# The low parts of the query and key weights, formed by VectorE instead of GpSimd, in an eight-core diffusion block

## The diff under test

Units 0 and 1 stay with GpSimd. VectorE forms the low parts of units 2 to 15: that of the next pair's query ahead of its work on the first key chunk, that of the next pair's key behind its work on the second. A new semaphore, `unit_lo`, counts them, and all who waited for those low parts wait for it.

```diff
+        def wait_unit_lo(eng, n):
+            if n < 2:
+                eng.wait_ge(w_lo, NWV + n + 1)
+            else:
+                eng.wait_ge(unit_lo, n - 1)
 ...
         def load_raw(eng, r):
             place, _, before = RAW_PLACE[r]
             if before is not None:
-                eng.wait_ge(w_lo, before + 1)
+                if before < NWV:
+                    eng.wait_ge(w_lo, before + 1)
+                else:
+                    wait_unit_lo(eng, before - NWV)
 ...
             def query(p):                       # TensorE
                 w = unit[2 * p % UNIT_SLOTS]
-                pe.wait_ge(w_lo, NWV + 2 * p + 1)
+                wait_unit_lo(pe, 2 * p)
 ...
             def key(p, c):                      # TensorE
-                pe.wait_ge(w_lo, NWV + 2 * p + 2)
+                wait_unit_lo(pe, 2 * p + 1)
 ...
+            def unit_low(n):                    # VectorE
+                dst, src = split_view(NWV + n, 1)
+                hi, _ = split_view(NWV + n, 0)
+                dve.wait_ge(w_hi, NWV + n + 1)
+                dve.tensor_tensor(dst, src, hi.bitcast(F32), ALU.subtract).then_inc(unit_lo, 1)
 ...
                 if p >= 1:
                     difference(p - 1)
+                if p + 1 < NPAIR:
+                    unit_low(2 * p + 2)
                 key(p, 0)
                 if p + 1 < NPAIR:
                     query(p + 1)
                 if p >= 2:
                     out_low(p - 2)
                 jobs(JOBS_STEP[p][1])
                 key(p, 1)
+                if p + 1 < NPAIR:
+                    unit_low(2 * p + 3)
                 jobs(JOBS_STEP[p][2])
 ...
             for p in range(NPAIR + 1):          # GpSimd
-                for r in (2 * p + 2, 2 * p + 3):
-                    if r < NUNIT:
-                        split_lo(NWV + r)
```

More of the change, by code:

```diff
@@ L288, in build @@
         h_lo_pool = sem("h_lo_pool")
-        w_hi, w_lo, wv_used = sem("w_hi"), sem("w_lo"), sem("wv_used")
+        w_hi, w_lo, unit_lo, wv_used = sem("w_hi"), sem("w_lo"), sem("unit_lo"), sem("wv_used")
         v_acc, v_ready = sem("v_acc"), sem("v_ready")
@@ L496, in _ @@
                 elif q == 3:
-                    sp.wait_ge(w_lo, NWV + NUNIT)
+                    wait_unit_lo(sp, NUNIT - 1)
                     sp.dma_start(x_res[:], a["x_own"]).then_inc(xres_in, 16)
```

## The program it belongs to

```python
q, k, v = jnp.split(h @ w_qkv[j], [qk_w, 2 * qk_w], axis=-1)
qx, kx = rope_2d(qx, ang_row, ang_col), rope_2d(kx, ang_row, ang_col)
s = einsum('bqhd,bkhd->bhqk', qb, k) * scale           # k: context and latent keys
p = softmax(s).reshape(b, h2 // 2, 2, Q_BLOCK, -1)
w = p[:, :, 0] - lam * p[:, :, 1]
out = einsum('bhqk,bkhe->bqhe', w, v)
```

## The kernel as it stood

| | |
|---|---|
| time, median of 3 | 700.14 us (692.48 to 703.74) |
| the profiled execution | 694.59 us, its slowest core's span 692.8 us |
| spans of the eight cores | 677.0 to 692.8 us |
| busy: TensorE, VectorE, ScalarE, GpSimd | 88%, 79%, 47%, 30% of the span |
| chain that ended last | PE 40%, DVE 30%, issue 12%, DMA 11%, ACT 3%, POOL 1% |
| 204 to 226 us | PE 20.90, DVE 21.41, POOL 3.92 us busy, granted clock 0.81 |
| 248 to 270 us | PE 20.46, DVE 20.73, POOL 7.49 us busy, granted clock 1.00 |
| 315 to 338 us | PE 22.16 (of 23), DVE 19.95, POOL 7.19 us busy, granted clock 1.00 |
| low parts of units on GpSimd (L1508) | 16, 2.37 to 3.40 us each, from 178.8 to 341.5 us |

### One profiled run, no edit

The page is one execution under the profiler, slowest core; times in us unless marked ns, Lnnn a source line. Parts: engine busy times, 40 slices in busy tenths (PEclk is TensorE's granted clock), DMA queues, the critical chain, the costliest instruction groups (busy, mean ns, idle before and its releaser), DMA issues.

```text
span 692.8 us, 7356 instructions; the slowest of 8 cores (677.0 to 692.8 us)
## 1 busy us (share of the span) xinstructions
PE 608.2 (88%) x2690; PEld 494.1 (71%) x2690; DVE 547.9 (79%) x678; ACT 325.7 (47%) x411; POOL 205.5 (30%) x83
## 2 busy tenths in 40 slices
PE   6667499999969999989998859999989587999996
PEld 3445387888757787778777648887868466888885
DVE  0999997746989899899876967899978677656682
ACT  3345551412302124232423848777775365676750
POOL 0246415102621224124301232553006602442200
PEclk9879688888868999999999989999998686888888
DMA  8991079898877746656338796999999542999930
GB/s 240 341 339 67 0 220 278 271 302 272 264 265 227 236 146 226 207 184 204 132 127 313 251 355 226 323 335 341 337 347 348 186 182 103 332 338 326 339 140 31
DMA packets 34006, 168.03 MB, mean 243 GB/s; under 512 B 3633, under 2 KB 4017, under 8 KB 22705
## 3 DMA queue, kind: packets, MB, share of 16 engines
q1 hardware_dynamic: 30546, 156.02, 67.0%
q10 hardware_dynamic: 3424, 11.54, 5.3%
HBM read 167.01 MB, written 0.52 MB: 242 GB/s over the span
## 4 chain that ended last, share of the span: by engine, by line
PE 40%; DVE 30%; issue 12%; DMA 11%; ACT 3%; POOL 1%; SPq 0%; DVEq 0%; POOLq 0%; ACTq 0%
DVE ada_ring L1124 10%; DMA ada_ring<-in_w_adaT 9%; PE ps L529 8%; PE ps L531 8%; PE ps L530 8%; DVE ada_first L1124 3%; PE ps L612 2%; PE ps L614 2%; PE ps L613 2%; DMA ada_first<-in_w_adaT 2%; PE ps L628 2%; DVE x_seg L1119 2%; PE ps L730 2%; DVE square_sums L1113 2%; PE ps L602 1%
## 5 line engine op out<-in xcount | busy, mean ns | idle before, releaser
L1290 DVE TENSOR_TENSOR post_split<-post_raw,post_split 128x2048 fp32r<-128x2048 f32 x65 | 164.4, 2558 | 29.1 <-ACT post_split L972 28.9
L972 ACT ACTIVATE post_split<-post_raw 128x2048 fp32r<-128x2048 f32 x82 | 153.3, 1909 | 12.5 <-PE ps L531 12.5
L1124 DVE CUSTOM_DVE_ANT_0 ada_ring<-ada_ring,c_row 128x1024 f32<-128x1024 f32 x80 | 114.6, 1461 | 29.2 <-DMA ada_ring<-in_w_adaT 29.0
L1523 POOL TENSOR_TENSOR post_split<-post_raw,post_split 128x2048 fp32r<-128x2048 f32 x17 | 89.2, 5248 | 91.4 <-ACT post_split L972 91.4
L529 PE MATMUL ps<-post_split,hT 128*128 128x512 f32 x208 | 88.7, 427 | 0.0
L530 PE MATMUL ps<-post_split,hT 128*128 128x512 f32 x208 | 86.3, 415 | 0.0
L531 PE MATMUL ps<-post_split,hT 128*128 128x512 f32 x208 | 86.2, 415 | 0.0
L529 PE MATMUL ps<-wv_split,h_all 128*128 128x512 f32 x160 | 72.0, 450 | 11.4 <-DVE h_all L1148 9.6
L612 PE MATMUL ps<-h_all,wqk_split 128*128 128x512 f32 (+1 forms) x192 | 70.8, 369 | 0.0
L530 PE MATMUL ps<-wv_split,h_all 128*128 128x512 f32 x160 | 70.3, 440 | 0.0
L531 PE MATMUL ps<-wv_split,h_all 128*128 128x512 f32 x160 | 70.2, 439 | 0.0
(11 more groups left out here) (156 smaller groups left out, 1049.7 us busy)
## 6 DMA issues: line engine op xcount, KB each, us to landing
post_raw<-in_w_post SPq DMA_DIRECT2D x82, 1024.0 KB, 7.9
ada_ring<-in_w_adaT SPq DMA_DIRECT2D x92, 512.0 KB, 5.2
ada_first<-in_w_adaT SPq DMA_DIRECT2D x8, 1024.0 KB, 22.1
w_raw<-in_w_qk ACTq DMA_DIRECT2D x16, 512.0 KB, 4.4
x_seg<-in_x_segs SPq DMA_DIRECT2D x5, 1024.0 KB, 19.9
w_raw<-in_w_v SPq DMA_DIRECT2D x4, 512.0 KB, 20.8
row<-in_rows SPq DMA_DIRECT2D x4, 512.0 KB, 12.2
w_raw_wv<-in_w_v SPq DMA_DIRECT2D x2, 512.0 KB, 21.8
```

What stands on the lines that cost most here:

```text
L972: act.activation(pws[:, q % PSPLIT, 0], praw[place][:], ACT.Copy).then_inc(p_hi, 1)
L1124: dve.tensor_tensor_reduce(product, weights, c[:], 1.0, 0.0, ALU.mult, ALU.add, dst).then_inc(job_done, 1)
L1290: dve.tensor_tensor(pws[:, q % PSPLIT, 1], praw[PRAW_PLACE[q][0]][:], pws[:, q % PSPLIT, 0].bitcast(F32), ALU.subtract).then_inc(p_lo_dve, 1)
L1523: pool.tensor_tensor(pws[:, q % PSPLIT, 1], praw[PRAW_PLACE[q][0]][:], pws[:, q % PSPLIT, 0].bitcast(F32), ALU.subtract).then_inc(p_lo_poo ...
```

## A guess before measuring

TensorE was taken to set the pace from the second attention pair on, 22.8 us a period. Waits of 2.1 + 1.1 us for some six pairs, 19 us, less about 2, on 700 us gave 717 us, range 707 to 727.

## Measured

Change in run time: +2.9%.

| | before | after |
|---|---|---|
| time, median | 696.31 us (4 runs, 692.34 to 703.74) | 714.84 us (4 runs) |
| ratio after to before | | 1.0287, 95% interval 1.0218 to 1.0356 |
| the profiled execution, slowest core's span | 694.59 us, 692.8 us | 715.17 us, 713.2 us |
| busy: TensorE, VectorE, GpSimd | 88%, 79%, 30% | 82%, 79%, 23% |
| six steps, from the second to the eighth query copy, mean of the cores | 140.0 us | 163.6 us |

The ratio leaves out the executions in which the cores of one die ran longer at a lower granted clock, such as one of 725.37 us after.

A forecast was written before the change was run, and what follows sets the result against it.

The forecast's parts named there:

- The total: Whole kernel: 700 us before plus 17 us gives 717 us; chance of slower 0.63.
- the query's low part stands behind the weight difference on VectorE: Next pair's query: low part ready at 321.0 us, TensorE starts at 318.93, so it waits 2.1 us a pair.
- The block in ScalarE's queue: ScalarE's raw key load waits for the key's low part, delaying the context-key copy behind it; counted 1.1 us a pair.
- 3.2 us for each pair, "less about 2 us in the earlier pairs": Attention pairs: 2.1 + 1.1 us for each of some six, 19 us, less about 2 us where VectorE lagged.
- the relief from GpSimd: VectorE beside fewer GpSimd subtractions: rotary product 0.68 us instead of 1.67, paying in earlier pairs, about 2 us.
- VectorE's total hardly moves: VectorE in each pair: two added subtractions, 2.3 us, partly come back through shorter products; its order matters.
- Later stages keep their work: 717 us.: Stages after attention: work unchanged, so the kernel takes 700 + 17 = 717 us.
- half of the waits vanish in VectorE's slack, 708 us: Early pairs: VectorE is slowest, so only some 8 us are lost, no difference of 2%; same had chance 0.32.

## Looking back

### Why the prediction was right, and where it was not

**The total.** Forecast was a loss of 17 us, from the 700 us then measured to 717; measured were 18.5 us, from 696.31 to 714.84. The direction holds. That the size fits so well is in part luck: the six steps from the second to the eighth query lost 23.6 us and not 17, 3.6 us more were lost ahead of them, and four cores of the kernel before, the slowest among them, spent 9 us more in the last feed-forward, where a second profile of the same kernel shows it on two.

**Main cause: the query's low part stands behind the weight difference on VectorE.** Forecast: TensorE waits 2.1 us for it in each of six steps, 13 us. Measured: 14.7 us in six steps. With the queries' low parts alone back on GpSimd the six steps took 149.0 instead of 163.6 us and the kernel was 1.2% slower than before and not 2.9%. In a kernel where ScalarE's load stands behind its copies, the same subtraction moved ahead of the maxima, all else alike, took the time from 719.9 to 702.7 us. That TensorE waits there is shown; so is that the place, not the work, makes most of it.

**The block in ScalarE's queue.** Forecast: the load that waits for the key's low part delays the copies behind it, 1.1 us a step, 7 us. As a wait it was right: the gap between the transposes and the value products went from 4.2 to 10.3 us in six steps. As a term of a sum it was not. With that load put behind the copies the gap closed and the kernel was not faster (1.040 of before, against 1.029), for VectorE's last dot product ahead of the maxima then waited for its rows, 3.35 us in one step, and TensorE's wait for the query's low part rose from 14.7 to 21.8 us. With this term alone, the queries' parts being on GpSimd, six steps took 9 us more than before. The two terms do not add up one by one: where one wait of TensorE is taken away, VectorE's chain, the rows, the maxima and what follows them, lies closely under it.

**The step that failed: 3.2 us for each pair, "less about 2 us in the earlier pairs".** The six steps cost 23.6 us (140.0 to 163.6), not 17. One by one they lost 2.6, 3.2, 5.0, 4.0, 4.3 and 4.5 us: the first two 5.8 us together, near the forecast, the other four 17.8 us where four times 3.2 gives 12.8. The first of the six had also run at a granted clock of 0.80 before and 0.91 after, so its small loss does not show the relief from GpSimd. Two terms were left out. The query products often run at the lower clock behind the wait, 3.30 us instead of 2.08 in one step, and 17.2 instead of 12.9 us for the six. TensorE's waits for the context keys grew by 1.7 us. In all, TensorE's idle time in the six steps went from 6.5 to 27.3 us. How much of the 23.6 us is the slower query is not settled: with products put into TensorE's wait the six queries took 13.0 us, and six steps, on the six cores of higher clock, still 163.0.

The relief itself is real. Twelve subtractions of 1.22 us put 14.6 us on VectorE in six steps, and its busy time rose by 7.1 (126.7 to 133.8), since products that had run beside GpSimd got shorter, the rotary product read 0.68 us and not 1.67. So "VectorE's total hardly moves" holds by half. It bought no time that can be seen: VectorE waited longer, for rows of `w_ada` (10.8 us against 6.4), for the keys (7.3 against 0.3) and for the copy of the query (6.1 against 0.4). Why the rows come later is not shown; a load of rows waits for an earlier dot product to free its slot.

**"Later stages keep their work: 717 us."** This holds. The attention stage ended 27 us later in the mean of the cores (first modulation of the next stage at 438 against 411 us), but the slowest core's span grew by 20 us only, because the two profiles differ in the last feed-forward. Before, four cores ran it in 110 us (granted clock 0.80 to 0.81), the others in 101 us (0.96 to 0.97); after, all eight took 101 us. The change is not shown to do this: in a second profile of the kernel before, unchanged, two cores took 110 us and six 101. On the four cores before that took 101 us the span was 677.0 to 684.5 us, after it was 701.5 to 713.2 on all eight, 27 us more in the mean. Two windows of that stage, before and after (columns: stretch, us, busy time and count of PE, PEld, DVE, ACT, POOL, then granted clock, DMA share, GB/s):

```profile
575.00:690.00 115.00, 111.27 (x434) 92.53 (x434) 73.94 (x62) 67.88 (x65) 25.82 (x7) 0.80 0.69 238
```

```profile
606.00:705.00 99.00, 96.41 (x424) 79.08 (x424) 79.41 (x56) 67.12 (x61) 24.69 (x5) 0.96 0.81 276
```

The first is core 1 before, the second core 3 after, the slowest of each profile. Why some cores get the lower clock in some executions is not shown.

**The rival "half of the waits vanish in VectorE's slack, 708 us"** missed. The first two of the six steps did lose less than the others, but no wait vanished: the two forecast waits came to 20.8 us in six steps (14.7, and 6.1 more in the gap), where 3.2 us a step give 19. VectorE's idle time grew from 13.7 to 30.1 us, and yet it is in the chain: where a wait of TensorE was taken away, VectorE put another in its place. With both orders mended and all subtractions still on VectorE the kernel stayed 1.7% slower than before, and the six steps 8 us longer. One subtraction of 1.22 us a step then stood ahead of the maxima, so this rest may be the work itself or again its place.

### What to carry to other kernels

Moving a small operation to an engine with a similar busy share is priced by its place in that engine's order: find who consumes the result, and what the engine does just ahead of it. Look too for instructions that wait for the moved result only to free a buffer; a load issued from a compute engine's queue holds back everything behind it, as here the copies on ScalarE. And before adding two such waits, ask which engine's chain lies next under the one that is shortened.

### What the runs showed of the hardware

A subtraction or product of VectorE with both inputs in SBUF did not run beside GpSimd's subtraction. The 128x1024 subtraction of VectorE took 1.22 us by itself and 3.36 us when it began 0.98 us after GpSimd's began; it ended 1.08 us after GpSimd's ended, which is nearly its own length. All 48 such subtractions in that profile's six steps took 3.36 us. Operations of VectorE that read PSUM did not stretch: the shuffle from PSUM beside GpSimd's subtraction in the profile before took 0.75 us, as without. The Trainium skill, "SBUF — State Buffer", section "SBUF: two separate sides", calls the pair of ports that the two engines share an exclusive lock, held for a whole instruction, where a VectorE operation with two SBUF inputs meets a GpSimd operation that reads SBUF. The times above agree. Removing the collision is no gain in itself: of two kernels with half of the subtractions moved, one lost 1.2% and one 5.0%, by where the rest collided and who waited.

TensorE ran at its lower clock behind a short wait: 2.04 us without products followed a stretch at a granted clock of 1.00 (2.4 GHz), and the next 3.3 us were at 0.59 in the mean, most of them at 1.2 GHz; with products put into the wait every one of 48 queries took 2.08 to 2.30 us (the longest at a granted clock of 0.81). Of the 48 queries in the six steps of the eight cores after the change, all behind waits of 2.0 us or more, 19 ran at full speed (2.14 to 2.15 us) and 29 took 2.8 to 3.75 us. The 19 stood behind waits of 2.0 to 3.2 us, so the length of the wait alone does not tell it.

A third value, 0.81, was granted to pairs of cores and not to a whole die: in the last feed-forward of the kernel before, cores 0, 1, 6 and 7 had it, cores 2 to 5 did not, and 110 us stood against 101.
